# Fetching the turned x by ScalarE's DMA queue and the first weight slab by the sync queue

**Profiler page.** One profiled execution on the slowest core, in us unless ns is written; L12 is line 12 of the kernel. 1 busy time (PEld: TensorE's weight loads), 2 busy tenths in 40 slices (PEclk: granted clock), 3 DMA queues, 4 the chain that ended last, 5 costly groups with the idle time before them and its releaser, 6 DMA issues.

```text
span 1029.3 us, 11105 instructions
## 1 busy us (share of the span) xinstructions
PE 991.3 (96%) x4556; PEld 381.3 (37%) x4556; DVE 227.3 (22%) x622; ACT 152.2 (15%) x263; POOL 23.9 (2%) x28
## 2 busy tenths in 40 slices
PE   9999999999999999999999999999999999999996
PEld 7655533333333333333333333333333333333332
DVE  2082442222221111211122222101222221111112
ACT  2061311111111111111111101101111011111112
POOL 1700000000000000000000000000000000000000
PEclk9999999999999999999999999999999999999999
DMA  9999699999999999999999999999999999999995
GB/s 348 385 418 392 224 341 392 430 428 435 433 427 427 435 427 437 430 413 427 436 433 432 432 428 434 434 432 432 428 433 433 432 430 430 427 427 428 427 425 208
DMA packets 25517, 423.81 MB, mean 412 GB/s; under 512 B 3089, under 2 KB 3986, under 8 KB 5938
## 3 DMA queue, kind: packets, MB, share of 16 engines
q1 hardware_dynamic: 24386, 422.08, 97.0%
q10 hardware_dynamic: 1104, 1.32, 0.4%
HBM read 422.34 MB, written 1.05 MB: 411 GB/s over the span
## 4 chain that ended last, share of the span: by engine, by line
PE 65%; DMA 32%; DVE 1%; issue 1%; ACT 0%; POOLq 0%; SPq 0%; DVEq 0%
PE ps L1317 33%; DMA ring<-in_w_mlp 32%; PE ps L1338 12%; PE ps L1366 3%; PE ps L1271 3%; PE ps L1097 3%; PE ps L1053 3%; PE ps L1173 3%; PE ps L1078 2%; PE ps L1087 1%; PE ps L1157 1%; PE ps L1196 1%; DMA ring<-in_w_in 0%; PE ps L1291 0%; PE ps L1263 0%
## 5 line engine op out<-in xcount | busy, mean ns | idle before, releaser
L1317 PE MATMUL ps<-ring,gathered_t 128*64 128x512 f32 x2040 | 457.5, 603 | 24.5 <-DMA ring<-in_w_mlp 24.4
L1317 PEld LDWEIGHTS ps<-ring,gathered_t 128*64 128x64 f32 x2040 | 152.4, 139 | 310.1 <-issue 295.5
L1338 PE MATMUL ps<-ring,feat_t 128*64 128x512 f32 x1024 | 226.8, 595 | 1.3
L987 DVE COPY pick_now<-pick 96x64 bf16 (+1 forms) x31 | 5.9, 191 | 620.4 <-PE ps L1317 620.4
L1338 PEld LDWEIGHTS ps<-ring,feat_t 128*64 128x64 f32 x1024 | 70.7, 137 | 136.8 <-issue 127.9
L634 ACT ACTIVATE feat_t<-feat_t 128x512 f32<-128x512 f32 x32 | 20.2, 630 | 453.5 <-DVE feat_t L930 453.5
L1366 PE MATMUL ps<-feat_t,scatter 64*128 64x512 f32 x256 | 63.6, 615 | 0.0
L1271 PE MATMUL ps<-x_sb,hot 128*64 128x512 f32 x248 | 60.0, 604 | 0.0
L640 ACT ACTIVATE feat_t<-ps 128x512 f32<-128x512 f32 x32 | 19.1, 598 | 230.0 <-PE ps L1338 230.0
L634 ACT ACT_TABLE_LOAD x32 | 41.1, 1283 | 16.9 <-DVE n_extra L975 16.3
L1053 PE MATMUL ps<-ident,feat_t 128*128 128x128 f32 x252 | 39.4, 280 | 1.4 <-DVE feat_t L937 1.2
(11 more groups left out here) (198 smaller groups left out, 449.3 us busy)
## 6 DMA issues: line engine op xcount, KB each, us to landing
ring<-in_w_mlp SPq DMA_DIRECT2D x67, 4096.0 KB, 20.1
ring<-in_w_mlp SPq DMA_DIRECT2D x39, 2048.0 KB, 19.9
ring<-in_w_mlp SPq DMA_DIRECT2D x37, 1024.0 KB, 9.4
ring<-in_w_in SPq DMA_DIRECT2D x4, 2048.0 KB, 15.1
ring<-in_w_out_heads SPq DMA_DIRECT2D x1, 2048.0 KB, 21.4
ring<-in_w_out_gate SPq DMA_DIRECT2D x2, 1024.0 KB, 7.2
ring<-in_w_in SPq DMA_DIRECT2D x1, 1024.0 KB, 9.0
x_sb<-in_x_rows SPq DMA_DIRECT2D x2, 512.0 KB, 9.8
```

Source lines behind the costliest of these rows:

```text
L1317: last = mm(up_ps[64 * j:64 * j + 64, i, :], gathered_t[:, k, :], up_cols(weights, i, j), start=False, stop=(k == U1 - 1))
L1338: last = mm(y_ps[64 * j:64 * j + 64, :], act_t[:, 2 * i + b, 64 * j2:64 * j2 + 64], units(unit)[:, at + 512 * j:at + 512 * j + 512], start ...
```

**Starting point.**

| | us |
|---|---|
| median of three runs (lowest, highest) | 1031.0 (1030.14, 1031.81) |
| the profiled execution, its own time | 1031.19 |
| its span in the profile | 1029.3 |
| TensorE busy | 991.3 (96%) |
| VectorE busy | 227.3 (22%) |
| ScalarE busy | 152.2 (15%) |
| packets of the sync queue (q1), share of 16 DMA engines | 97.0% |
| packets of ScalarE's queue (q10), share of 16 DMA engines | 0.4% |

**Reference program.**

```python
h = rms_norm(x, mix_norm_g[l])
proj = h @ w_in[l]                     # 1024 x 2560, five slabs of 512 columns
z, q, k, v = jnp.split(proj, ...)      # gMLP u|v, queries, keys, values
g_out = rms_norm(gmlp_sgu(gelu(z), ...), gmlp_out_g[l])
d_out = diff_attention(q, k, v, ...)
x = x + jnp.concatenate([g_out, d_out], axis=-1) @ w_out[l]
x = x + moe(rms_norm(x, ffn_norm_g[l]), ...)   # top 4 of 32 experts, 12.6 MB of weights each
return rms_norm(x, final_norm_g)
```

**Patch.** The four pieces of `x_t` are issued from ScalarE's queue in place of the sync queue, where they alternated with the four pieces of the first slab. On ScalarE's queue the first piece of `x_t` is issued ahead of `vec_cols`, and the other three behind it, before anything else that ScalarE does. Sizes, destinations and semaphores are the same.

```diff
@@ block.sync
             c = W_IN_ORDER[0]
             for n, (lo, hi) in enumerate(K_PIECES):
-                sp.dma_start(feat_t[:, lo:hi, :], a["x_t"][:, lo:hi, :]).then_inc(x_t_in[n], 16)
                 sp.dma_start(win_slot(0)[:, lo:hi, :], a["w_in"][c, :, lo:hi, :]).then_inc(k_in[n], 16)
             for t in range(TT):
                 sp.dma_start(x[:, t, :], a["x_rows"][:, t, :]).then_inc(x_in[t], 16)
@@ block.scalar
-            act.dma_start(vec_cols[:, :], a["columns"]).then_inc(vec_in, 16)
+            for n, (lo, hi) in enumerate(K_PIECES):
+                act.dma_start(feat_t[:, lo:hi, :], a["x_t"][:, lo:hi, :]).then_inc(x_t_in[n], 16)
+                if n == 0:
+                    act.dma_start(vec_cols[:, :], a["columns"]).then_inc(vec_in, 16)
```

**Outcome.** Change in run time: +0.25%.

| | before | after |
|---|---|---|
| median, 8 runs each on the same chips | 1031.64 us | 1033.93 us |
| lowest, highest | 1030.14, 1032.62 | 1033.28, 1034.88 |
| the profiled execution, its own time | 1031.19 | 1034.88 |
| its span | 1029.3 | 1033.0 |

The changed kernel takes 1.0025 times as long (95% interval 1.0016 to 1.0034); between the medians lie 2.3 us. The profiled execution of the changed kernel is the slowest of its eight, so the 3.7 us between the two profiles are more than the 2.3 us between the medians; the traces say where the time goes, the medians how much it is.

The account below looks back on a forecast made before the run. It took TensorE's wait for its first operands, and late pieces during the first slab, as the bound. An earlier first matmul (0.4 us) plus recovered lateness (0.8) gave 1031.0 - 1.2 = 1029.8 us, range 1027.6 to 1031.8.

Parts of the forecast that it names:

- I put the first matmul 0.4 us earlier.: At the kernel's start: 0.44 us of issue goes from ahead of the first slab piece, so TensorE begins 0.4 us earlier.
- 2.4 us are lost to late pieces.: First slab: its 56 matmuls take 14.52 us but are worth 12.1; the 2.4 us between were put to late pieces.
- 0.8 us to win back from earlier pieces: First slab's matmuls: a third of the 2.4 us lost, 0.8 us, was counted as coming back.
- the small pieces themselves hold the DMA rate down: DMA from 3.0 to 6.0 us: engines busy 0.97 and 0.87 at only 172 and 234 GB/s, blamed on small pieces too.
- The slower side: At the start: slab's larger packets take most of the shared DMA engines, turned x lands later; 2.5 us lost, 1033.5, chance 0.08.
- the shift would be passed on whole: From first slab through attention and experts to the end: the whole gain of 1.2 us was expected to reach the end.

**Why the prediction was wrong.**

The time was forecast at 1029.8 us, in the range 1027.6 to 1031.8, and came out at 1033.93, against 1031.64 for the kernel before in the same runs: 2.3 us slower in place of 1.2 faster.

**The main cause.** The first matmul needs three things: the first block of the slab, the first block of x, and the gains in `vec_cols`. The change puts the last two on ScalarE's queue while the sync queue is full of slab pieces from the first microsecond on, and beside these they come late. `vec_cols` lands 7.5 us after the start instead of 3.8, and TensorE begins at 8.10 us instead of 5.42. With the first piece of x alone on ScalarE's queue the kernel took 1.9 us more than before. With the slab's later pieces held back until `vec_cols` was there, all else as changed, it took only 1.2 us more, `vec_cols` took 4.13 us in place of 6.28, and TensorE began at 5.95 us.

In the profiled execution the second slab began 3.4 us late, 2.7 of them from the late start. The other 0.7 us are TensorE's half rate, which lasted until about 14 us, 5.9 us after the first real matmul, where it had been 4.4 us before the change. That length differs from trace to trace without regard to the change: with `vec_cols` first the 56 matmuls of the first slab took 13.90 us, with the first piece of x alone moved 14.01.

**"I put the first matmul 0.4 us earlier."** This is the step that failed. The forecast took the 0.44 us of issue ahead of the slab's first piece off the start, and took the transfers' time in flight as given. The first slab piece, issued 0.44 us earlier, took 4.7 us in place of 4.2 and landed at 5.5 us, no earlier than before (5.4); and the first matmul had other inputs, which were slowed far more. A first matmul starts with the last of its inputs; the forecast followed only the one that had been last before.

**"2.4 us are lost to late pieces."** Wrong as well. In the kernel before TensorE has no wait inside the first slab. What stretches its 56 matmuls is that some ten of them, until about 9.8 us, run at half rate: one every 0.43 us, in records of 634 ns, against one every 0.22 us and 379 ns later on (count: ns min/median/max, first and last start):

```profile
L1078 PE MATMUL ps<-feat_t,ring x7: 634/634/634, 6.4 to 9.0; 128*128 128x256 f32 x7
```

```profile
L1078 PE MATMUL ps<-feat_t,ring x8: 379/379/380, 9.8 to 11.4; 128*128 128x256 f32 x8
```

Ten times 0.21 us is most of the 2.4 us. The granted clock reads 1.00 in those windows, but in the trace with the first piece of x alone moved it reads 0.50 from 8 to 11 us, with the same 634 ns, and 1.00 with 379 ns afterwards: these are TensorE's 1.2 and 2.4 GHz. The page "TensorE: Matmul & The Clock Gate" of the Trainium skill (Part 1) has a TensorE that was idle run at 1.2 GHz. The traces agree: TensorE is idle until 1.14 us, its 16 filler matmuls then run at the half pace (421 ns each, where the last of a row of 30 take 272), and the first real ones after them too, whether the pause between is 0.7 us, as before the change, or 3.4 us, as after it. With 30 filler matmuls in place of 16 in the changed kernel the half rate was gone, which shows that it was no lack of data. There were no 0.8 us to win back from earlier pieces.

**That the small pieces themselves hold the DMA rate down** the rows don't bear out. In the kernel before the packets from 4 to 6 us, 1.5 KB on average, moved 0.43 MB in 88.0% of the engines' time. In the changed kernel those of ScalarE's queue from 8 to 10 us, 1.8 KB on average, moved 0.17 MB in 22.2% of it. At the full share that would be some 240 and 380 GB/s, an estimate from these rows. The low rate belongs to the first microseconds more than to the size; its cause stays open.

**The slower side.** The forecast named this mechanism, larger packets of the slab taking the engines and the turned x landing later, with 2.5 us and a chance of 0.08. The size was near (2.3 us), though nothing had been worked out for it. It did not name `vec_cols`, the input that came last. The chance was too low: with the DMA engines busy for 0.97 and 0.87 of the time from 3 to 6 us there was little for a second queue to add; what it could do was to change which transfer comes first.

**That the shift would be passed on whole** held. The second slab begins 3.37 us later, the first expert 3.38 us later, and the experts' wait for weights stays at 24.9 us against 24.4. With `vec_cols` alone issued late, TensorE began 7.8 us late, the trace's span grew by 8.2 us and the median by 8.9.

**What was not it.** Where `vec_cols` stands on its queue: put ahead of the first piece of x it landed by 4.2 us, the piece of x came late in its place, and the kernel was as slow as the change (2.9 us above the kernel before by the medians, interval 1.5 to 3.6). The late pieces 2 to 4 of x: moved alone they cost 0.6 us (interval -0.1 to 1.9). They begin to bind only once TensorE runs at full rate from the start; then it waited 1.1 us for the third block of x. How the loss of 2.3 us divides below a microsecond can't be read from medians whose intervals are 2 us wide.

**What to carry to other kernels.**

When the DMA engines are already busy, as here, a second queue gives no bandwidth; it only changes who is served when. Count all inputs of the first matmul, the few KB of constants too, put them ahead of the bulk transfers, and look what the other queue starts beside them. Before claiming a gap as lost to data, look whether the engine's own instructions are longer there.

**What the runs showed of the hardware.**

- At the start, with transfers issued side by side, two queues got nearly equal numbers of packets: 172 and 162, 152 and 161, 93 and 94, 112 and 116 in the four windows of 2 us from 4 to 12 us.
- It isn't so for a late one. A transfer of 12.5 KB issued at 4.76 us, alone on ScalarE's queue, took 7.85 us. It moved nothing before 8 us, while the sync queue had more than 2 MB issued ahead of it, and then 75 packets against 208 from 8 to 10 us. What the queues share ahead of the turns stays open, as no run here tells it.
- The DMA engines can be busy and slow: 280 packets in the window 4 to 6 us of the kernel before carried 0.43 MB in 0.88 of the engines' time, and 117 in the window 10 to 12 us carried 0.83 MB in 0.99. Packets of much the same size as the first ones did better later, so size alone is not the reason.
- TensorE ran a part of its first slab at half rate in seven of the eight kernels traced here; the exception is the one with 30 filler matmuls ahead of it. Where the profile had the clock of that stretch it read 0.50; in the others it read 1.00 although the matmuls took 634 ns in place of 379.
- A TensorE at half pace can hide late data: taking the half pace away (six matmuls in 2.1 us became eleven) uncovered a wait of 1.1 us and left the median where it was.
